# A hybrid decoder step: two samples' compressed sums moved behind the heads, and a reordered start

## The diff under test

The sums of samples 6 and 7 leave the passes of the heads: six sums stand in pass 0, five in passes 1 to 6 and six in pass 7, where seven stood in each. Of the remaining 14, ten stand behind the last head's states and four behind the prompt's compressed keys; their gathers use four buffers in memory that the heads have left. Within a pass the second sum, which stood between the two halves of the chunk states, is gone, and the gate product (`silu(h, 3, ...)`) stands ahead of the last sums. GpSimd asks for gathers up to four sums beyond those of the passes before. At the start the parameter rows are loaded by ScalarE's queue, ScalarE waits for one constant instead of all, VectorE copies the parameters behind the first tile's normalization, the last tile has banks of its own, and the first projection begins with three tiles written and the last tile's transposes inside it. The convolution constants stand later in VectorE's and TensorE's orders.

```diff
         cring = [view(CROW, a_kvt + i * CROW) for i in range(4)]
-        cacc, crot = cring[0:2], cring[2:4]
         a_h = at[0]
...
         nqT = view(KD * N).rearrange("p (k n) -> p k n", n=N)
+        a_pr = at[0]
         pr = [[view(T) for _ in range(2)] for _ in range(2)] + [[view(T), scanm[:, 0:T]]]
...
         pcm = view(NH * CB).rearrange("p (h c) -> p h c", c=CB)
-        gsig = pT[0][0].rearrange("p j t -> p (j t)")[:, 0:N - 2 * P]
+        gsig = pT[1][1].rearrange("p j t -> p (j t)")[:, 0:N - 2 * P]
+        SBH = SB - 2
+        crows = [cring, [mem[:, a:a + CROW] for a in (a_r, a_r + CROW, a_pr, a_pr + CROW)]]
+        def cacc(b):
+            return crows[int(b >= SBH)][b % 2]
+        def crot(u):
+            return crows[int(u >= 7 * SBH)][2 + u % 2]
+        UH = [0] + [6 + 5 * h for h in range(HH - 1)] + [7 * SBH]
         pcT = [view(T).rearrange("p (g t) -> p g t", t=P), avm.rearrange("p i r c -> p (i r c)").rearrange("p (g t) -> p g t", t=P)]
...
-            rows_of_x(0)
-            rows_of_x(1)
-            for k, a in enumerate((g_pm, g_pf)):
-                sp.dma_start(prow[8 * k:8 * k + 8, :], a.rearrange("l (k p) -> (l k) p", p=P)).then_inc(par_in, 16)
-            sp.dma_start(prow[16:32, :], lb_lg.rearrange("l (k p) -> (l k) p", p=P)).then_inc(par_in, 16)
-            sp.dma_start(prow[32:33, :], hg_g).then_inc(par_in, 16)
-            for i in range(2, TT):
+            for i in range(TT):
                 rows_of_x(i)
...
-            for v, x in ((ident, 0.0), (ones, 1.0), (penf, 0.0), (hmask, 1.0), (hmask_s, 1.0), (scanm, 1.0),
-                         (cmask, 1.0), (cmask_s, 1.0), (cm01, 1.0), (c16, 0.0), (epsc, EPS), (pnew, NEG), (zerob, 0.0)):
+            for v, x in ((epsc, EPS), (ident, 0.0), (ones, 1.0), (penf, 0.0), (hmask, 1.0), (hmask_s, 1.0), (scanm, 1.0),
+                         (cmask, 1.0), (cmask_s, 1.0), (cm01, 1.0), (c16, 0.0), (pnew, NEG), (zerob, 0.0)):
                 c(g.memset(v[:], x))
...
                         wait(pool, cg_used, 7 * (b - 1))
-                        pool.indirect_dma_start(cacc[b % 2], None, cache_rows,
+                        pool.indirect_dma_start(cacc(b), None, cache_rows,
                                                 bass.IndirectOffsetOnAxis(pidx[:, b, q:q + 1], 0)).then_inc(ca_in[b % 2], 16)
...
                         wait(pool, cg_used, u - 1)
-                        pool.indirect_dma_start(crot[u % 2], None, cache_rows,
+                        pool.indirect_dma_start(crot(u), None, cache_rows,
                                                 bass.IndirectOffsetOnAxis(pidx[:, b, q:q + 1], 0)).then_inc(cr_in[u % 2], 16)
...
-            def gather_to(total):
-                gather(total - gathers[0])
+            def gather_through(u):
+                total = min(8 * (u // 7) + u % 7 + 2, 8 * SBH)
+                gather(max(total - gathers[0], 0))
...
                                     cm2.unsqueeze(2).to_broadcast([P, 2, P]), ALU.mult).then_inc(vm_ok, 1)
-                gather_to(8 * h + 7)
+                gather_through(UH[h] + 4)
                 wait(pool, u_ok, 6 * h)
...
                 pool.dma_start(s0s[h % 2], st_hg[0, :, h, :, :].rearrange("b k v -> k b v")).then_inc(s0_in[h % 2], 16)
-                gather_to(8 * h + 6)
+                gather_through(UH[h] + 3)
                 if h > 0:
...
                 masked_values(h)
-            gather_to(8 * SB)
+            gather_through(7 * SBH - 1)
             states_out(HH - 1)
             pool.wait_ge(state_out, 32 * HH)
+            pool.wait_ge(ohg_ok, HH)
+            gather(8 * (SB - SBH))
             for b in range(SB):
...
             a.preload_act_table_set("natural_log_exp_and_others")
+            for k, g in enumerate((g_pm, g_pf)):
+                act.dma_start(prow[8 * k:8 * k + 8, :], g.rearrange("l (k p) -> (l k) p", p=P)).then_inc(par_in, 16)
+            act.dma_start(prow[16:32, :], lb_lg.rearrange("l (k p) -> (l k) p", p=P)).then_inc(par_in, 16)
+            act.dma_start(prow[32:33, :], hg_g).then_inc(par_in, 16)
             for q in range(4):
...
-            act.wait_ge(const, NCST)
+            act.wait_ge(const, 1)
             for i in range(TT):
...
                 factor(n, st_ss[0:n, 0, i:i + 1], st_rs[0:n, 0, i:i + 1])
+            act.wait_ge(const, NCST)
             act.wait_ge(dconst, 1)
...
                 act.wait_ge(ef_ok, h + 1)
+                if h == 0:
+                    act.wait_ge(rep_ok, 1)
                 a.activation(fb[h % 2], rb[h % 2], ACT.Ln, scale=oml[:, h:h + 1], bias=lb[:, h:h + 1]).then_inc(lf_ok, 1)
...
                 else:
-                    act.wait_ge(cg_used, SB * 7)
+                    act.wait_ge(cg_used, SBH * 7)
                     kv_rows(U_KV)
...
-            dve.wait_ge(econst, 1)
-            link(v.tensor_copy(par[:, :], ps[:, 4, 0:33]))
-            l0, l1 = par[:, 16:24], par[:, 24:32]
-            link(v.tensor_tensor(lbt[:, 0, :], l0, l1, ALU.max))
-            v.tensor_tensor(lbt[:, 1, :], l0, lbt[:, 0, :], ALU.subtract)
-            v.tensor_tensor(lbt[:, 2, :], l1, lbt[:, 0, :], ALU.subtract).then_inc(dconst, 1)
...
+            def tile_pair(i):
+                return 3 if i == TT - 1 else i % 2
             norm_tile(0)
+            dve.wait_ge(econst, 1)
+            link(v.tensor_copy(par[:, :], ps[:, 4, 0:33]))
             for i in range(TT):
...
                     norm_tile(i + 1)
-                tile_out(i, i % 2, 0, i + 1)
+                tile_out(i, tile_pair(i), 0, i + 1)
+            l0, l1 = par[:, 16:24], par[:, 24:32]
+            link(v.tensor_tensor(lbt[:, 0, :], l0, l1, ALU.max))
+            v.tensor_tensor(lbt[:, 1, :], l0, lbt[:, 0, :], ALU.subtract)
+            v.tensor_tensor(lbt[:, 2, :], l1, lbt[:, 0, :], ALU.subtract).then_inc(dconst, 1)
...
                     b, q = divmod(u, 7)
-                    acc = cacc[b % 2]
+                    acc = cacc(b)
                     if q == 0:
...
                     dve.wait_ge(cr_in[u % 2], 16 * (u // 2 + 1))
-                    ins = v.tensor_tensor(acc, acc, crot[u % 2], ALU.add)
+                    ins = v.tensor_tensor(acc, acc, crot(u), ALU.add)
                     if q < 6:
...
                     silu(h, 0, qb, 2 * h + 1)
-                if h == 0:
-                    conv_consts()
                 if old:
...
                     chunk_states(h - 1, 0)
-                if new:
-                    rowsum(1)
-                if old:
                     chunk_states(h - 1, 1)
...
                     rowsum(1)
+                    if h == 0:
+                        conv_consts()
                     kq(h)
...
                 if new:
-                    rowsum(1)
                     silu(h, 3, gb, 2 * h + 2)
-                    rowsum(2)
+                    rowsum(UH[h + 1] - sums[0])
...
             link(v.memset(vcz, 0.0))
+            rowsum(10)
             dve.wait_ge(proj, U_CM + 1)
...
             mark(v.memset(pcm, 0.0))
+            rowsum(7 * SB - sums[0])
             dve.wait_ge(gt_ok, 1)
...
-            for i in range(TT):
+            for i in range(PT):
                 pe.wait_ge(xn_ok, i + 1)
...
                 transposes(i, i % 2, xn[i % 2])
+            def first_unit():
+                lhs = wcol(0, 0)
+                weights(0)
+                pe.wait_ge(hT_ok, PT - 1)
+                for a in range(2):
+                    for k in range(KD):
+                        if a == 0 and k == KD // 2:
+                            pe.wait_ge(xn_ok, TT)
+                            transposes(PT, 3, xn[PT % 2])
+                        mm = t.matmul(ps[:, a, 0:NHF], lhs(k), hT[:, k, a * NHF:(a + 1) * NHF], start=(k == 0), stop=(k == KD - 1))
+                    if a == 0:
+                        pe.wait_ge(hT_ok, TT)
+                mm.then_inc(proj, 1)
...
-            pe.wait_ge(hT_ok, TT)
             def h_first(h):
...
                 for k in range(4):
-                    if h < HH:
+                    if h == 0 and k == 0:
+                        first_unit()
+                    elif h < HH:
                         head_unit(h, k)
...
                         kv_unit(U_KV + k)
-                    if h == 0 and k == 0:
+                    if h == 0 and k == 1:
                         conv_consts()
```

## What the kernel has to compute

```python
h = rmsnorm(x, g_pre)                  # x: 512 + 64 rows of 1024
z = h @ w_in                           # all head groups from one projection
# branch A, 8 heads of 128 x 128 state (HGRN2)
logf = log(lbh + (1 - lbh) * sigmoid(f));  k = (1 - lbh) * sigmoid(-f)
o, s_new = hgrn2_scan(silu(q), logf, k, v, s0)     # chunks of 32
o_hg = rmsnorm(o, norm_g) * silu(g)
# branch B, compressed part: means over blocks of 32 rows of each sample's 4096 cached rows
past_c = pool_c[page_table].reshape(B, PAST_LEN, 2, KVH, HD)
kc = concat(block_means(past_c), block_means(kvc))
o_c, imp = compressed_branch(q, kc, q_pos)         # then top-k blocks, window, gates
u = sigmoid(gA) * o_hg + sigmoid(gB) * o_nsa
x = x + rmsnorm(u @ w_out);  x = x + rmsnorm(conv_ffn(rmsnorm(x)))
```

## The kernel as it stood

| | |
|---|---|
| median of 3 runs | 1722.35 us (1716.12 to 1727.54) |
| profiled execution | 1722.62 us, span 1720.9 us |
| TensorE busy | 1646.8 us (96%) |
| VectorE busy | 907.5 us (53%) |
| ScalarE busy | 540.4 us (31%) |
| GpSimd busy | 571.4 us (33%) |
| chain that ended last | PE 85%, DVE 7%, DMA 3%, issue 2%, ACT 1% |
| HBM | 236.09 MB read, 19.29 MB written |

### Its profile

How to read it: one execution, slowest core, us unless ns; L and a number is a source line. 1 busy time by engine, 2 the same in 40 slices (tenths; PEclk the granted TensorE clock), 3 DMA queues, 4 the chain that set the end, 5 groups by cost and what they waited for, 6 DMA issues and landing times.

```text
span 1720.9 us, 25318 instructions
## 1 busy us (share of the span) xinstructions
PE 1646.8 (96%) x9368; PEld 1137.5 (66%) x9368; DVE 907.5 (53%) x1672; ACT 540.4 (31%) x1309; POOL 571.4 (33%) x630
## 2 busy tenths in 40 slices
PE   7999999999999889988999999999799999999998
PEld 5677777777877555556777777764677777753333
DVE  6788788861001777764555542333577777740002
ACT  3223233322111445545666641112222222220101
POOL 2333323221000234257776521400455565520000
PEclk9999999998999999999999999999899999999999
DMA  8787787846260000048999963420422233221211
GB/s 268 261 271 248 264 271 269 289 167 215 70 157 3 11 17 23 2 118 272 298 286 293 285 215 98 132 86 19 122 74 74 75 83 85 65 74 41 82 46 55
DMA packets 201013, 248.78 MB, mean 145 GB/s; under 512 B 32201, under 2 KB 173850, under 8 KB 192538
## 3 DMA queue, kind: packets, MB, share of 16 engines
q1 hardware_dynamic: 178556, 137.70, 27.3%
q0 software_dynamic: 21248, 109.46, 18.6%
q10 hardware_dynamic: 1088, 0.00, 0.0%
HBM read 236.09 MB, written 19.29 MB: 148 GB/s over the span
## 4 chain that ended last, share of the span: by engine, by line
PE 85%; DVE 7%; DMA 3%; issue 2%; ACT 1%; POOL 0%; SPq 0%; ACTq 0%; DVEq 0%; POOLq 0%
PE ps L2272 23%; PE ps L1815 10%; PE ps L2401 9%; PE ps L1826 5%; PE ps L2177 4%; PE ps L2226 4%; PE ps L2190 4%; PE ps L2027 4%; PE ps L2339 4%; DMA mem<-in_cache_cmp_kv,pidx 3%; PE ps L2119 2%; DVE mem L1302 2%; PE ps L2073 2%; PE ps L2086 2%; PE ps L2234 2%
## 5 line engine op out<-in xcount | busy, mean ns | idle before, releaser
L2272 PE MATMUL ps<-mem 128*128 128x288 f32 x1296 | 324.7, 408 | 3.0 <-DMA mem<-in_w_up 3.0
L2272 PEld LDWEIGHTS ps<-mem 128*128 128x128 f32 x1296 | 245.5, 191 | 69.9 <-DMA mem<-in_w_up 3.1
L1815 PE MATMUL ps<-mem 128*128 128x288 f32 x1024 | 257.9, 410 | 1.0 <-DVE mem L1237 1.0
L1815 PEld LDWEIGHTS ps<-mem 128*128 128x128 f32 x1024 | 192.0, 190 | 56.8 <-issue 4.6
L775 POOL DMA_INDIRECT mem<-in_cache_sel_kv,sidx x192 | 182.5, 951 | 68.4 <-issue 52.2
L1302 DVE TENSOR_TENSOR mem<-mem 128x2048 f32<-128x2048 f32 x56 | 147.8, 2640 | 51.1 <-DMA mem<-in_cache_cmp_kv,pidx 51.0
L2401 PE MATMUL ps<-mem 128*128 128x512 f32 x352 | 162.0, 604 | 0.0
L729 POOL DMA_INDIRECT mem<-in_cache_cmp_kv,pidx x56 | 56.0, 999 | 226.4 <-DVE mem L1302 175.7
L2401 PEld LDWEIGHTS ps<-mem 128*128 128x128 f32 x352 | 63.5, 189 | 80.1 <-issue 80.0
L784 POOL TENSOR_SCALAR mem<-mem,ssm,gate 128x512 f32<-128x512 f32 (+3 forms) x43 | 33.5, 780 | 235.4 <-DVE ssm L1500 235.4
L1601 DVE TENSOR_TENSOR mem<-ps,mem 128x512 f32<-128x512 f32 x64 | 44.2, 691 | 99.6 <-PE ps L2190 82.8
(11 more groups left out here) (391 smaller groups left out, 2620.3 us busy)
## 6 DMA issues: line engine op xcount, KB each, us to landing
mem<-in_cache_sel_kv SPq DMA_DIRECT2D x320, 128.0 KB
mem<-in_w_up SPq DMA_DIRECT2D x44, 512.0 KB, 5.2
mem<-in_w_in SPq DMA_DIRECT2D x32, 512.0 KB, 5.9
mem<-in_w_in SPq DMA_DIRECT2D x14, 1024.0 KB, 10.0
mem<-in_w_down SPq DMA_DIRECT2D x10, 1024.0 KB, 5.1
mem<-in_state_win_kv SPq DMA_DIRECT2D x16, 512.0 KB
out<-in_state_win_kv POOLq DMA_DIRECT2D x8, 1008.0 KB, 15.3
mem<-in_x_prompt SPq DMA_DIRECT2D x8, 512.0 KB, 5.5
```

The lines of the kernel that those rows point to most:

```text
L1815: mm = t.matmul(ps[:, 2 * (u % 2) + a, 0:NHF], lhs(k), hT[:, k, a * NHF:(a + 1) * NHF], start=(k == 0), stop=(k == KD - 1))
L2272: mm = t.matmul(ps[:, bank, 0:NHF], lhs[:, k, :], rhs[:, k, :], start=(first and k == 0), stop=(k == KD // 2 - 1), skip_group_check=True)
```

## Measured

Faster: a run takes 1.1% less time than it did.

The changed kernel takes 1699.87 us (median of 9 runs, 1696.64 to 1707.72) against 1720.61 us before (9 runs, 1712.95 to 1727.54): ratio 0.9891, interval 0.9872 to 0.991, so 1.1% faster. The profiled execution after took 1707.34 us, one of the two longest of the nine, at a mean granted clock of 0.984; the four shortest ran at 0.989 to 0.990. The traces are therefore compared by stretches, not by their ends.

What follows compares the result with a forecast made beforehand. The prediction took TensorE to bound the kernel almost everywhere, held up in the heads by VectorE's waits for gathers. From 1722.35 us it took 8 us for the heads and 3 us for the start: 1711 us, range 1700 to 1721.

Steps and rivals of the forecast that it cites:

- TensorE sets the order of the work: Almost everywhere TensorE sets the order; in the heads its matmuls fill a 42.78 us pass unless VectorE waits for gathers.
- 8 us come back in the heads: In the heads, fewer sums and gathers per pass remove TensorE's stalls, 9.6 us over four passes; 8 us counted back.
- Another 3 us come from the earlier start: At the start, first matmuls need not wait until 18.52 us, as enough columns are written by 16.09 us: 3 us.
- The ten sums that stand behind the heads: Between the heads and the query projections, ten moved sums take about 60 us and fit into some 86 us.
- The way to a slower kernel: Behind the heads, ten sums run serially, about 109 us; queries stand still some 23 us: 1734 us; slower by over 1%: 0.07.

## Review

### Why the prediction missed the size, and what made the kernel faster

The main cause: in the heads of the kernel before, a gather of the compressed cache could be asked for only when a buffer had been added up, and only two buffers rotated, so landing and sum formed one chain through all passes. Two rows of the kernel before, over 18 to 400 us, show both sides of it: GpSimd waiting for a sum before it asks, and VectorE waiting for a landing (us in total, times, longest):

```profile
POOL mem L729 <- DVE mem L1302: 175.7, 43, 9.8
DVE mem L1302 <- DMA mem<-in_cache_cmp_kv,pidx: 51.0, 24, 5.3
```

One landing on the chain of waits took 8.57 us and one sum 2.30 us, there were eight gathers and seven sums in a pass, and TensorE's own 42.3 us did not always hide them: the passes took 42.8 to 47.7 us. Two samples' sums out of the heads leave five sums in most passes, and from 83.17 us on each pass but the last takes 42.3 us with TensorE busy throughout. With gathers cut to a quarter and VectorE's sums at full length, the passes were 42.3 us in the old kernel (1706.35 us, one run); with full gathers and the sums cut to a quarter, 42.3 us too (1699.35 us, one run). With five sums left in the old order the kernel took 1698.11 us, as the whole change (1699.87 us): the new order and the new points of asking are not the cause.

The Trainium skill, page "Perfetto Trace Analysis", section "Optimization Strategy", says that the same gap again and again on the engine that should be full can mean that there is not enough SBUF or PSUM for the next tile, and names the buffer count. The trace agrees in so far as the gap recurs at one place: TensorE waited ahead of the state updates six times in the kernel before (7.7 us in all) and seven times with seven sums grouped behind the gate product (39.5 us in all). No run here changed the number of buffers.

Point by point:

- TensorE sets the order of the work, and VectorE's waits for gathers hold it up in the heads: right, as the passes of 42.3 us with small gathers and with short sums show, but wait and sum count together: with short sums VectorE waited longer for gathers (74.0 us against 51.0 us), and the passes were even. One reading behind it was wrong. The prediction has VectorE waiting 8.57 us for a gather; 8.57 us is the time from asking to landing, during which VectorE mostly did other work. It stood idle 1.99 us ahead of that sum, and never longer than 5.3 us in the heads:

```profile
166.85 2.29 DVE L1302 TENSOR_TENSOR mem<-mem 128x2048 f32<-128x2048 f32 x1 [1.99 <-DMA mem<-in_cache_cmp_kv,pidx]
```

- 8 us come back in the heads ("I count 8 us back in the heads"): the step that failed, a term of the sum that was sized too small. From the first projection to the end of the heads the change gave 17.74 - 3.57 = 14.17 us (14.97 us from the end of the first projection's first unit, where the lead is 2.77 us). The prediction took a pass of 42.78 us for one that nothing holds, where the floor is 42.30 us: the first 32 matmuls of that pass took 8.24 us at a granted clock of 0.95, against 7.76 us at 1.00 in the pass behind it. And of the excess that it saw (9.6 us in four passes and more in others) it counted only a part, where nearly all of it went. Those four passes fell from 180.74 to 169.19 us, by 11.55 us; only the last pass, in which three sums still stand in a row behind the gate product, gave nothing (44.09 us before, 44.90 us after). The excess included matmuls at the lower clock behind the stalls, which went with them: in the two longest passes (47.68 and 46.43 us, granted clock 0.94 and 0.96) TensorE was busy for 44.99 and 43.95 us, and not for 42.30 us.
- Another 3 us come from the earlier start: as a lead it was right (3.57 us at the start of the first projection, 2.77 us at the end of its first unit), as a separate term of a sum it was wrong. With the start alone changed the kernel took 1719.39 us against 1720.65 us, ratio 0.9996 (0.9979 to 1.0014): the gathers began no sooner (21.21 us against 20.85 us), so TensorE only came earlier to the same wait and stood there longer (4.78 us against 1.69 us). The start pays only together with the moved sums: without it the rest of the change gives a ratio of 0.9939, with it 0.9891. In the traces it is worth 3.1 us through the heads, from 44.06 to 40.94 us at the first transposes of the values and from 339.40 to 336.27 us at the last ones; the medians, 1706.22 and 1699.87 us, are 6.35 us apart. What the rest is stays open.
- The ten sums that stand behind the heads, ahead of the compressed keys, take about 60 us and fit beside TensorE: right. From the first gather at 392.73 us to the tenth sum's end at 450.66 us it is 57.9 us, 17.11 us before TensorE's result that VectorE waits for next. The way to a slower kernel, sums one behind the other, did not come about.
- The time: 1711 us forecast, range 1700 to 1721 us; 1699.87 us measured, just under the range's low end. As ratios it is 0.9934 forecast from 1722.35 us, and 0.9891 (0.9872 to 0.991) measured: the direction was right and the gain about two thirds larger than forecast. A gain of over 1%, which came about, had been given a chance of 0.26 only.

### What to carry to other kernels

When a loop runs at the rate of a small ring of buffers, take landing, use and asking as one chain, and count the whole excess of the loop over its slowest engine's own time as what relief can give, the clock lost behind the stalls included. A head start that was handed to this loop was worth nothing (ratio 0.9996) until the chain itself had slack: add gains only after asking which chain each of them shortens. With seven uses of the ring's buffers in a pass, spreading them out was some 50 us faster than putting four in a row; with five it made no difference that could be measured.

### What was not expected

- With the new start, the order of seven sums and its points of asking move the kernel from 1719.39 to 1768.99 us, while with five sums they move nothing (1698.11 and 1699.87 us). With four of the seven in a row, 18.85 us of a pass go by without a gather being asked for, and 17.91 us of them GpSimd waits for a sum: so it is the place of the sums that counts, and not the points of asking.
- A sum did not always take 2.3 us. In the pass from 131.96 us of the kernel before, two of the seven took 4.7 and 3.6 us on the chain of waits, while GpSimd multiplied beside them (four products from 136.28 to 138.60 us, one from 142.12 to 143.17 us).
- The transfers were not at their limit at 265 to 285 GB/s: with short sums a pass moved 312 GB/s. The Trainium skill's page "DMA: Bandwidth & Descriptors", section "Specifications", puts the HBM limit of one core at about 358 GB/s, half of the 716 GB/s of a stack that two cores share. No run here shows that limit: no pass shown went above 312 GB/s.
- Eight state updates took 2.08 us behind a wait of 4.78 or 5.49 us, and 1.06 us without one. The granted clock over the 2.08 us was 0.50 both times, the lower of its two levels (1.2 and 2.4 GHz).
